# Two experts' products alternating in each column half, and 36 instead of 24 context tiles among the expert pairs

## What was changed

In `expert_product` the loop over the experts is now inside the loop over the column halves: e0 half 0, e1 half 0, e0 half 1, e1 half 1. Both weights of a slice are asked for ahead of it, and both are given back behind it.

The context tiles become 36, six behind each of pairs 0 to 5 instead of four. The first twelve are the context half of layer 0's fillers 1 to 12, evacuated by ACT with a copy and stored into the context columns of `spilled_projections`; the other 24 are the merge gates as before. This takes 6 more load units. In return layer 0's fillers 1 to 12 are computed for the image tokens alone (IMG, as in layer 1), and stored likewise.

```diff
-CONTEXT_GATES = [(b, g) for f in range(0, KT, 2) for b in range(3) for g in (f, f + 1)]
-GATES_PER_PAIR = 4
+GATES = [8 * b + g for f in range(0, KT, 2) for b in range(3) for g in (f, f + 1)]
+CONTEXT_TILES = [("fill", i) for i in range(1, 13)] + [("gate", n) for n in GATES]
+TILES_PER_PAIR = 6
...
-        for b, g in context_gates_after(j):
-            c0 = B2["merge"] + b * D + g * P
-            out.append((("cgate", b, g), "w_in_2", (0,), None, np.arange(c0, c0 + P)))
+        for kind, n in context_tiles_after(j):
+            c0 = n * P + (B2["merge"] if kind == "gate" else 0)
+            if kind == "fill":
+                c0 = (B2["ggate"], B2["mgate"], B2["pgate"])[(n - 1) // 4] + (n - 1) % 4 * P
+            out.append((("ctx", kind, n), "w_in_2", (0,), None, np.arange(c0, c0 + P)))
...
                 for k in range(KT):
-                    for e in range(2):
-                        w = weights((kind, j, e), k)
-                        before(e, k)
-                        for half in range(2):
+                    both = [weights((kind, j, e), k) for e in range(2)]
+                    before(0, k)
+                    for half in range(2):
+                        for e in range(2):
                             ins = mm(ps[e * 64:e * 64 + 64, half * 512:(half + 1) * 512],
-                                     src[:, k, e * 64:(e + 1) * 64], w[:, half * 512:(half + 1) * 512],
+                                     src[:, k, e * 64:(e + 1) * 64], both[e][:, half * 512:(half + 1) * 512],
                                      k == 0, k == KT - 1)
-                            if half == 0:
+                            if (half, e) == (0, 0):
                                 refill(ins)
-                        done()
-                        if (e, k) == (1, KT - 1):
-                            ins.then_inc(psum_full, 1)
-                        else:
-                            refill(ins)
-                        after(e, k)
+                    done(2)
+                    if k == KT - 1:
+                        ins.then_inc(psum_full, 1)
+                    else:
+                        refill(ins)
+                    after(1, k)
...
-                    project_tile(name, ("fill", l, i), ALL if i == 0 else own)
+                    project_tile(name, ("fill", l, i), ALL if i == 0 else IMG)
...
-                evac(("cgate", *CONTEXT_GATES[i]), cStage[s], n=CTX, func=ACT.Sigmoid)
-                act.wait_ge(*E.taken("cgate", *CONTEXT_GATES[i]))
-                act.dma_start(dram["context_gates"][i, :, :], cStage[s]).then_inc(sem(f"context_spilled{s}"), 16)
+                kind, n = CONTEXT_TILES[i]
+                evac(("ctx", kind, n), cStage[s], n=CTX, func=ACT.Sigmoid if kind == "gate" else ACT.Copy)
+                act.wait_ge(*E.taken("ctx", kind, n))
+                to = dram["context_gates"][n, :, :] if kind == "gate" else dram["spill"][n, :, 0:CTX]
+                act.dma_start(to, cStage[s]).then_inc(sem(f"context_spilled{s}"), 16)
...
-                    cols_of = ALL if i == 0 else own
+                    cols_of = ALL if i == 0 else IMG
```

More of the change, by code:

```diff
@@ L55, in window_q_cols, with context_tiles_after @@
     return np.r_[t * 64:t * 64 + 64, (t + 4) * 64:(t + 4) * 64 + 64]
-CONTEXT_GATES = [(b, g) for f in range(0, KT, 2) for b in range(3) for g in (f, f + 1)]
-GATES_PER_PAIR = 4
-def context_gates_after(j):
-    return CONTEXT_GATES[j * GATES_PER_PAIR:(j + 1) * GATES_PER_PAIR]
+GATES = [8 * b + g for f in range(0, KT, 2) for b in range(3) for g in (f, f + 1)]
+CONTEXT_TILES = [("fill", i) for i in range(1, 13)] + [("gate", n) for n in GATES]
+TILES_PER_PAIR = 6
+def context_tiles_after(j):
+    return CONTEXT_TILES[j * TILES_PER_PAIR:(j + 1) * TILES_PER_PAIR]
 def stream_plan():
@@ L303, in program @@
     e0 = first_expert // 2
-    e1 = e0 + PAIRS * 3 * KT + len(CONTEXT_GATES) // 2
+    e1 = e0 + PAIRS * 3 * KT + len(CONTEXT_TILES) // 2
     ring_order = [(e0 + i) % NSLOT for i in range(NSLOT)]
@@ L623, in program @@
                   con[:, CCOL["rot_r"][0]:CCOL["rot_w"][1]]]
-        context_tiles = [n for n, name in enumerate(plan) if name[0] == "cgate"]
+        context_tiles = [n for n, name in enumerate(plan) if name[0] == "ctx"]
         eXE = split(area(XP + 16384, 1024), a=KT)
@@ L1360, in expert_product, with context_tile @@
                 for k in range(KT):
-                    for e in range(2):
-                        w = weights((kind, j, e), k)
-                        before(e, k)
-                        for half in range(2):
+                    both = [weights((kind, j, e), k) for e in range(2)]
+                    before(0, k)
+                    for half in range(2):
+                        for e in range(2):
                             ins = mm(ps[e * 64:e * 64 + 64, half * 512:(half + 1) * 512],
-                                     src[:, k, e * 64:(e + 1) * 64], w[:, half * 512:(half + 1) * 512],
+                                     src[:, k, e * 64:(e + 1) * 64], both[e][:, half * 512:(half + 1) * 512],
                                      k == 0, k == KT - 1)
-                            if half == 0:
+                            if (half, e) == (0, 0):
                                 refill(ins)
-                        done()
-                        if (e, k) == (1, KT - 1):
-                            ins.then_inc(psum_full, 1)
-                        else:
-                            refill(ins)
-                        after(e, k)
-            def context_gate(b, g):
-                i = CONTEXT_GATES.index((b, g))
+                    done(2)
[4 more added lines that the diff above has]
+                    after(1, k)
+            def context_tile(i):
                 n = context_tiles[i]
                 assert state["tile"] == n
-                weights("cgate", b, g)
+                weights(*plan[n])
                 hi, lo = split(cHigh[i % 2], a=KT), split(tile_parts(n), a=KT)
                 pe.wait_ge(*E.next("context_weight_high"))
-                ps = group("cgate", b, g)
+                ps = group(*plan[n])
                 for k in range(KT):
@@ L1450, in pair @@
                     pe.wait_ge(*E.next("context_parted", KT))
-                for b, g in context_gates_after(j):
-                    context_gate(b, g)
+                for t in context_tiles_after(j):
+                    context_tile(CONTEXT_TILES.index(t))
                 if not last:
@@ L1831, in context_high, with context_tile @@
                 if i >= 2:
-                    act.wait_ge(*E.written("cgate", *CONTEXT_GATES[i - 2]))
+                    act.wait_ge(*E.written("ctx", *CONTEXT_TILES[i - 2]))
                 act_(cHigh[i % 2], tile_at(n), ACT.Copy).then_inc(*E.sig("context_weight_high"))
-            def context_gate(i):
+            def context_tile(i):
                 s = i % 3
@@ L1939, in gates_of @@
                         if chunks is ALL:
-                            act.dma_start(mSG[:, s, 0:CTX], dram["context_gates"][CONTEXT_GATES.index((b, g)), :, :])\
+                            act.dma_start(mSG[:, s, 0:CTX], dram["context_gates"][8 * b + g, :, :])\
                                 .then_inc(sem(f"context_gate{s}"), 16)
@@ L2128, in pair @@
                         act_(Hhi[:, k, 0:CTX], H3[:, k, 0:CTX], ACT.Copy).then_inc(*E.sig("context_high"))
-                gates = range(j * GATES_PER_PAIR, j * GATES_PER_PAIR + len(context_gates_after(j)))
-                for i in gates[0:2]:
+                tiles = [CONTEXT_TILES.index(t) for t in context_tiles_after(j)]
+                for i in tiles[0:2]:
                     context_high(i)
@@ L2134, in pair @@
                 act_(eYhi, cols(tag, "exp_down"), ACT.Copy, scale=eGate).then_inc(*E.sig("expert_high"))
-                for i in gates:
-                    if i + 2 in gates:
+                for i in tiles:
+                    if i + 2 in tiles:
                         context_high(i + 2)
-                    context_gate(i)
+                    context_tile(i)
             act.wait_ge(*E.next("ctx2_loaded", 16))
@@ L2145, in _ @@
             for s in range(3):
-                act.wait_ge(sem(f"context_spilled{s}"), 16 * (len(CONTEXT_GATES) // 3))
+                act.wait_ge(sem(f"context_spilled{s}"), 16 * (len(CONTEXT_TILES) // 3))
             for k in range(KT):
@@ L3428 @@
     dram["values"] = nc.dram_tensor("neighbourhood_values", (SEQ, 512), f32, kind="Internal").ap()
-    dram["context_gates"] = nc.dram_tensor("context_gate_values", (len(CONTEXT_GATES), P, CTX), f32,
+    dram["context_gates"] = nc.dram_tensor("context_gate_values", (len(GATES), P, CTX), f32,
                                            kind="Internal").ap()
```

## The computation

```python
def expert_choice_ffn(h, w_router, w_gate, w_up, w_down):
    cap = CAPACITY_FACTOR * n // N_EXPERTS            # 2 * 512 // 16 = 64 tokens per expert
    aff = softmax(h @ w_router)
    gate, idx = lax.top_k(jnp.swapaxes(aff, 1, 2), cap)
    xe = h[bidx, idx]
    hid = silu(einsum('becd,edf->becf', xe, w_gate)) * einsum('becd,edf->becf', xe, w_up)
    ye = einsum('becf,efd->becd', hid, w_down) * gate[..., None]
    return zeros_like(h).at[bidx, idx].add(ye)
```

## Baseline

| | |
|---|---|
| Runs shown | 2878.33, 2883.96, 2892.18 us; median 2883.96 |
| The profiled execution's own time | 2888.74 us |
| Its span in the profile | 2886.93 us |
| Mean granted PE clock | 0.978 of full speed |
| Busy, share of the span | PE 95%, DVE 36%, ACT 33%, POOL 24% |
| Chain that ended last | PE 83%, DVE 6%, ACT 5%, DMA 3%, issue 2%, POOL 1% |
| DMA | 445.27 MB, mean 154 GB/s; some 420 GB/s in the expert stage |

### Profiler output for the unedited kernel

The page is one execution under the profiler, slowest core; times in us unless marked ns, Lnnn a source line. Parts: engine busy times, 40 slices in busy tenths (PEclk is TensorE's granted clock), DMA queues, the critical chain, the costliest instruction groups (busy, mean ns, idle before and its releaser), DMA issues.

```text
span 2886.9 us, 36759 instructions
## 1 busy us (share of the span) xinstructions
PE 2749.8 (95%) x15088; PEld 2073.5 (72%) x15088; DVE 1028.8 (36%) x1490; ACT 941.4 (33%) x1436; POOL 687.2 (24%) x325
## 2 busy tenths in 40 slices
PE   6999899999989999999999989999998999998998
PEld 4856777688755555553999976788897878676886
DVE  3435522511251111111237555531135175545114
ACT  5222434422343111110333344421134333443223
POOL 1202022044411111110222110433332231005444
PEclk9999999999999999999999999999999999999999
DMA  6244032022369999999322210322233221112222
GB/s 261 73 174 184 1 111 110 30 88 102 132 248 406 420 420 420 421 419 405 116 75 77 95 32 1 112 95 92 86 121 132 75 95 68 41 47 93 103 88 102
DMA packets 74413, 445.27 MB, mean 154 GB/s; under 512 B 7889, under 2 KB 14033, under 8 KB 26385
## 3 DMA queue, kind: packets, MB, share of 16 engines
q1 hardware_dynamic: 54720, 391.14, 34.4%
q10 hardware_dynamic: 15872, 27.27, 2.8%
q0 software_dynamic: 3664, 24.60, 2.2%
HBM read 421.22 MB, written 20.19 MB: 153 GB/s over the span
## 4 chain that ended last, share of the span: by engine, by line
PE 83%; DVE 6%; ACT 5%; DMA 3%; issue 2%; POOL 1%; SPq 0%; ACTq 0%; DVEq 0%; POOLq 0%
PE psum L747 79%; PE psum L750 4%; DMA ring<-in_weights 3%; DVE small L2448 1%; ACT arena L1888 1%; ACT arena L1866 1%; POOL weight_parts L3190 1%; ACT weight_parts L1794 1%; ACT hidden_high L1857 0%; DVE arena L2929 0%; DMA arena<-in_t_count 0%; ACT hidden L1851 0%; DMA residual<-in_acts 0%; ACT hidden L1850 0%; DVE merged_low L2516 0%
## 5 line engine op out<-in xcount | busy, mean ns | idle before, releaser
L747 PE MATMUL psum<-hidden_high,weight_parts 128*128 128x512 f32 (+2 forms) x2976 | 829.9, 372 | 24.3 <-issue 8.0
L3190 POOL TENSOR_TENSOR weight_parts<-ring,weight_parts 128x1024 fp32r<-128x1024 f32 x224 | 560.8, 2505 | 1226.5 <-ACT weight_parts L1794 1226.4
L747 PE MATMUL psum<-hidden_low,weight_parts 128*128 128x512 f32 (+2 forms) x1968 | 629.3, 370 | 1.5 <-DVE merged_low L2516 0.7
L747 PEld LDWEIGHTS psum<-hidden_high,weight_parts 128*128 128x128 f32 x2976 | 547.4, 190 | 112.8 <-issue 16.4
L1794 ACT ACTIVATE weight_parts<-ring 128x1024 fp32r<-128x1024 f32 x224 | 236.9, 1059 | 972.8 <-PE psum L747 935.4
L747 PE MATMUL psum<-arena 128*64 128x128 f32 (+8 forms) x2992 | 450.7, 359 | 4.9 <-ACT arena L1866 1.9
L747 PEld LDWEIGHTS psum<-hidden_low,weight_parts 128*128 128x128 f32 x1968 | 367.0, 189 | 51.3 <-issue 2.5
L747 PEld LDWEIGHTS psum<-arena 128*64 128x64 f32 (+3 forms) x2992 | 259.8, 156 | 154.8 <-issue 138.7
L1866 ACT ACTIVATE arena<-psum 128x512 f32<-128x512 f32 (+3 forms) x210 | 145.6, 700 | 342.3 <-PE psum L747 318.5
L747 PE MATMUL psum<-arena_parts,weight_parts 128*128 128x512 f32 (+2 forms) x1140 | 248.6, 375 | 1.7 <-ACT arena L1866 1.6
L747 PEld LDWEIGHTS psum<-arena_parts,weight_parts 128*128 128x128 f32 x1140 | 209.4, 191 | 34.1 <-ACT arena L1866 2.4
(11 more groups left out here) (332 smaller groups left out, 2636.5 us busy)
## 6 DMA issues: line engine op xcount, KB each, us to landing
ring<-in_weights SPq DMA_DIRECT2D x266, 1024.0 KB, 6.8
late_slots<-in_weights SPq DMA_DIRECT2D x52, 1024.0 KB, 9.2
arena<-in_weights SPq DMA_DIRECT2D x50, 1024.0 KB, 9.7
spilled_projections<-arena ACTq DMA_DIRECT2D x14, 384.0 KB, 2.3
arena<-spilled_projections ACTq DMA_DIRECT2D x3, 1536.0 KB, 12.3
residual<-in_acts SPq DMA_DIRECT2D x4, 768.0 KB, 8.2
arena<-in_bias POOLq DMA_DIRECT2D x1, 3072.0 KB, 10.8
arena<-in_t_count POOLq DMA_DIRECT2D x2, 1536.0 KB, 10.8
```

Source lines behind the costliest of these rows:

```text
L747: return nc.tensor.matmul(o, lhsT, rhs, start=start, stop=stop)
L3190: G_.tensor_tensor(parts[:, i % 2, 1, :], tile_at(t), parts[:, i % 2, 0, :], ALU.subtract).then_inc(*E.sig("tile_split"))
```

## Measured

The kernel now needs 1.1% more time.

The changed kernel takes 2915.36 us (median of 4 executions, 2911.86 to 2918.75), against 2883.38 for the kernel before beside it. The ratio is 1.0111, with a 95% interval of 1.0087 to 1.0135: 32 us slower. A second set of six executions gave 2912.62 us and 1.0097 (1.007 to 1.0123). The forecast was 2906 us, 2884 to 2920. The profiled execution took 2916.36 us, its span is 2914.5, and the mean granted clock 0.971.

The account below looks back on a forecast made before the run. PE was taken to bound expert pairs 0 to 5, only 1.6 us ahead of the transfers; +34.4 - 4 - 8.8 = +21.6 us, set against the runs' median of 2883.96, gave 2906 us, range 2884 to 2920.

Parts of the forecast that it names:

- Twelve tiles, +34.4: Expert stage, pairs 0 to 5: twelve more context tiles on PE's path at 2.87 us each, +34.4 us.
- third rival: Expert stage: blocks of six context tiles stall on their stores, +9 us, 2915 us; chance 0.09.
- Alternation, -4: Expert products, pairs 0 to 5: alternating experts saves edges where one column group works alone, 4 us of at most 9.2.
- Tiles 1 to 5 and 6 to 7, -1.5 and -4.5: Layer 0, around key transposes and in state products: shorter tiles save 1.5 us (-3 to +4) and 4.5 (3 to 5.6).
- Tiles 8 to 11, 0: Layer 0's chunk loop, one tile per chunk: DVE and ACT set the 14.55 us period with either tile, gain 0.
- a cold PE: Layer 0: the forecast fails if PE's clock falls more than allowed after new idle times, lengthening the shortened tiles.
- The last tile, -2.8: Layer 0's last fill tile: no DVE or ACT chain beside it, so its whole 2.8 us is saved.
- Sum of layer 0: forecast -8.8: Layer 0's twelve fills cut to image columns: 8.8 us saved in all, from 3 to 14.
- Second rival: Layer 0's chunk loop and key decays: the shorter tiles' full 33.8 us comes through, 2880 us; chance 0.12.
- First rival: Expert stage: alternation pays and pairs fall back to their transfers, +5.4 us there, 2880 us in all; chance 0.08.

Follow-up runs that it names:

- e6: Changed kernel, with POOL subtracting the low parts of layer 0's fills 1 to 11 on 8 of 1024 columns only: 2895.38 us, ratio 1.005.
- e5: Changed kernel, with idle products keeping PE busy in layer 0, ahead of the key transposes and chunks 1 to 4: 2909.67 us, ratio 1.0102.
- e4c: Changed kernel, with layer 0's fills 1 to 4 and 8 to 11 covering image and context again: 2904.31 us, ratio 1.0066.
- e8c: Changed kernel, with only fills 5, 6, 7 and 12 moved (28 context tiles), the other eight covering image and context: 2886.31 us, ratio 1.0009.
- e3b: Kernel before, with layer 0's fills 1 to 12 on image columns alone and their context columns computed nowhere: 2886.76 us, ratio 1.0023.
- e1: Kernel before, with only the new alternating order of the expert products: 2884.18 us, ratio 1.0001.

## Looking back

### Why the prediction was right, and where it was not

The time came out 7 to 9 us above the forecast and inside its range. The mechanism of the large term, the tiles on PE's path, was right. Two smaller terms were both too favourable, and layer 0's lies outside its own bounds (3 to 14 us); that the sum still fits owes something to the width of the range, for the sum's own upper end was 2915 us. Step by step:

- **Twelve tiles, +34.4.** Right. Measured: 2.85 us a tile instead of 2.87, which is +34.2 for twelve, and 5.62 to 5.64 us a pair, which is +33.7 to +33.8 for six. PE was the path, the six load units were hidden, and the stores stalled nothing though ACT waits for them in every block (third rival: ACT's wait is there, up to 2.40 us, but PE waits for no context tile's evacuation).
- **Alternation, -4.** Too much. It gives 0.05 us a product and 0.2 a pair, 1 us. The edges of 0.16 and 0.2 us are nearly all still there in the alternated order (1.86 - 1.716 = 0.14 and 13.89 - 8 x 1.716 = 0.16), so they are not time in which one column group works alone; that they come from the change between kinds of product is not shown. The lower end of my bounds was the better value.
- **Tiles 1 to 5 and 6 to 7, -1.5 and -4.5.** Together nearly right: DVE has reached the first chunk's A evacuation (L3021 before, L3025 after) 4.8 us sooner after the stretch's start (67.8 us against 72.5). But the two parts were otherwise: the key transposes start 2.3 us later, at +35.4 instead of +33.1. I had said that nothing in DVE's chain would be shortened. It was lengthened: shorter tiles bring POOL's splits closer together, and they hold up five of DVE's instructions there (three scans, L2944, L2953) instead of two. Three more are 6.4 us; 4.1 of these were covered, since DVE no longer waits 4.4 us for ACT behind the scans but 0.4.
- **Tiles 8 to 11, 0.** This is the step that failed. I took the period of 14.55 us as DVE's and ACT's with either tile, since layer 1 has it with short tiles, too. Two things were wrong in that. The period is not theirs alone: 2.1 us of it are a hold-up by a split, and without one it is 12.39 us (e6), so it matters where in the chunk the split falls. And layer 1's loop keeps PE busy with idle products in its pauses, and layer 0's does not. In the changed kernel the split fell ahead of the A operands in two chunks. PE paused for 4.25 and 4.67 us, came back at half clock, and each time the chunk took 16.4 us. It took both: with a PE kept warm the hold-up at the same place left the chunk at 14.55 us (e5), and a cold PE without one gave 13.34 (e6, 1593.88 to 1607.22). With the last chunks, where PE is the limit again, the loop gave back all of the 4.8 us and 1.5 more (A evacuation of the last chunk at +143.5 instead of +142.0). I had named a cold PE as what would make the forecast fail, and put it ahead of the key transposes only.
- **The last tile, -2.8.** It gave 1.3 in the changed kernel; in e4c and e8c, 160.88 - 134.5 = 26.4 us from the last A evacuation to the end against 29.3 before, it gave 2.9.
- **Sum of layer 0: forecast -8.8, measured +0.2.** Shown by e3b (the shorter fills alone: +0.4 in the stretch, ratio 1.0023) and by e4c and e8c (the four fills that I had counted, alone: -10.4). My 8.8 was the value of four tiles; shortening the other eight took it away again (e4c). The stretch differs by 10.7 us between the changed kernel and e4c. How it divides is shown only roughly: without splits -12.9, with a warm PE -4.1, and the two act on each other, since a DVE that is held up lengthens PE's pauses.
- **Second rival** (the saving comes through in full): wrong by e3b. **First rival**: wrong by e1.

With the terms as measured, +33.7 - 1 + 0.2 = +33 us; the two sets gave +32 and +30.

### What to carry to other kernels

Moving a product from one place to another gains only if it leaves a place where its engine is the limit for one where it is not; here it left a chain of DVE and ACT for the one stage that PE paces. Before an engine's work is shortened beside another engine's chain, look at what comes sooner because of it (here the splits on POOL, which held up DVE) and how the relieved engine behaves after a longer pause. And a period that matches between two loops is evidence only if both loops keep the engine equally busy in their pauses.

### What the runs showed of the hardware

- Products on different column groups (64 columns each) ran two at once, although four records of one group were issued ahead of four of the other's: 0.2176 us a record in that order, 0.2170 when alternated, against 0.52 for a product that had one group alone and started cold, and 0.44 for its last 11 records, at full clock (4.88 us from 819.69, kernel before).
- Behind pauses of 4.25 and 4.67 us PE's granted clock was 0.50 for the 7.09 us of 32 records, and stayed low for 2 to 5 us behind them (0.56 from 1604.8 to 1607.0, 0.51 from 1635.7 to 1641.0). Behind a pause of 1.51 us in e6 it was 0.58 from 1598.7 to 1604.9, and the same records took 6.17 us. After pauses of 0.2 to 0.3 us (e4c) they took 3.79 us.
- A subtraction of 128x1024 on POOL (2.4 us) held up one DVE instruction by 2.1 us, whether that one was 0.4 or 1.8 us long, where it met one whose inputs all lay in SBUF; one with an input in PSUM kept its length. 24 scans took 7.69 us with none, 11.93 with two and 14.06 with three such meetings.
